# Decoder layer on one core: memory keys and values projected between the group norm's products, sample state stepped inside the recurrence, key work per chunk pair

**Profiler page.** How to read it: one execution, slowest core, us unless ns; L and a number is a source line. 1 busy time by engine, 2 the same in 40 slices (tenths; PEclk the granted TensorE clock), 3 DMA queues, 4 the chain that set the end, 5 groups by cost and what they waited for, 6 DMA issues and landing times.

```text
span 2741.8 us, 50335 instructions
## 1 busy us (share of the span) xinstructions
PE 2595.5 (95%) x20493; PEld 2491.2 (91%) x20493; DVE 1084.8 (40%) x1851; ACT 514.3 (19%) x1036; POOL 1098.4 (40%) x866
## 2 busy tenths in 40 slices
PE   5999999999999999699996989979999999999998
PEld 4999999999999997589972889978999999999997
DVE  6332133213361574665537451173533213321323
ACT  4110011001120313423333231032211001100102
POOL 3444444444454341222203536204444444444442
PEclk8999999999999999899986899999999999999999
DMA  3111111111132111000011324144111111111111
GB/s 113 46 46 47 49 46 46 46 46 46 38 116 60 43 39 43 3 3 3 3 70 35 108 60 139 61 173 143 54 46 46 46 46 46 46 48 49 46 39 73
DMA packets 221871, 154.78 MB, mean 56 GB/s; under 512 B 10967, under 2 KB 211249, under 8 KB 221114
## 3 DMA queue, kind: packets, MB, share of 16 engines
q1 hardware_dynamic: 218698, 136.95, 16.6%
q10 hardware_dynamic: 2576, 16.11, 1.5%
q0 software_dynamic: 480, 0.05, 0.0%
HBM read 138.99 MB, written 14.07 MB: 56 GB/s over the span
## 4 chain that ended last, share of the span: by engine, by line
PE 89%; DVE 4%; issue 3%; ACT 2%; DMA 1%; POOL 0%; SPq 0%; DVEq 0%; ACTq 0%; POOLq 0%
PE bank L384 25%; PE bank L386 25%; PE bank L385 25%; PE bank L1022 2%; PE bank L1050 1%; PE bank L1037 1%; PE bank L1066 1%; PE bank L1070 1%; DMA q_rep<-q_d 1%; PE bank L1091 1%; DVE s_junk L1881 1%; PE bank L1102 1%; PE bank L997 1%; PE bank L1093 1%; PE bank L1081 1%
## 5 line engine op out<-in xcount | busy, mean ns | idle before, releaser
L357 POOL TENSOR_TENSOR w_hi<-raw,cst 128x512 fp32r<-128x512 f32 (+1 forms) x366 | 464.6, 1270 | 1192.9 <-PE bank L386 1060.7
L384 PE MATMUL bank<-h_hi,w_lo 128*128 128x344 f32 (+1 forms) x2856 | 915.5, 321 | 8.9 <-issue 7.5
L386 PE MATMUL bank<-h_hi,w_hi 128*128 128x344 f32 (+1 forms) x2856 | 913.1, 320 | 0.0
L385 PE MATMUL bank<-h_lo,w_hi 128*128 128x344 f32 (+1 forms) x2856 | 912.7, 320 | 0.0
L384 PEld LDWEIGHTS bank<-h_hi,w_lo 128*128 128x128 f32 (+1 forms) x2856 | 536.1, 188 | 11.2 <-issue 9.2
L362 POOL TENSOR_TENSOR w_lo<-raw,w_hi 128x512 fp32r<-128x512 f32 (+1 forms) x398 | 519.3, 1305 | 64.8 <-ACT w_hi L354 35.1
L386 PEld LDWEIGHTS bank<-h_hi,w_hi 128*128 128x128 f32 (+1 forms) x2856 | 536.3, 188 | 1.1
L385 PEld LDWEIGHTS bank<-h_lo,w_hi 128*128 128x128 f32 (+1 forms) x2856 | 535.2, 187 | 1.7
L386 PE MATMUL bank<-hid_hi,w_hi 128*128 128x344 f32 x1056 | 337.3, 319 | 0.0
L384 PE MATMUL bank<-hid_hi,w_lo 128*128 128x344 f32 x1056 | 337.2, 319 | 0.0
L385 PE MATMUL bank<-hid_lo,w_hi 128*128 128x344 f32 x1056 | 337.1, 319 | 0.0
(11 more groups left out here) (308 smaller groups left out, 3024.3 us busy)
## 6 DMA issues: line engine op xcount, KB each, us to landing
raw<-in_ffn_gate SPq DMA_DIRECT2D x88, 256.0 KB, 2.9
raw<-in_ffn_up SPq DMA_DIRECT2D x88, 256.0 KB, 2.8
raw<-in_ffn_down SPq DMA_DIRECT2D x80, 256.0 KB, 2.8
raw<-in_w_in SPq DMA_DIRECT2D x44, 256.0 KB, 2.8
cache<-in_cache_mem_k SPq DMA_DIRECT2D x8, 1024.0 KB, 6.3
cache<-in_cache_mem_v SPq DMA_DIRECT2D x8, 1024.0 KB, 5.5
x_save<-x ACTq DMA_DIRECT2D x1, 4128.0 KB, 12.5
x<-x_save ACTq DMA_DIRECT2D x8, 516.0 KB, 6.5
```

The source lines that it names most:

```text
L357: nc.gpsimd.tensor_tensor(w_hi[part], raw[part], cst[:, C_ONE:C_ONE + 1, 0:ph["width"]].to_broadcast([P, nk, ph["width"]]), ALU.mult)\
L384: nc.tensor.matmul(out, b, hi, start=first, stop=False)
L385: nc.tensor.matmul(out, a, lo, start=False, stop=False)
L386: m = nc.tensor.matmul(out, a, hi, start=False, stop=last)
```

**Timings so far.**

| what | value |
|---|---|
| time, median of 3 | 2746.28 us (2745.47 to 2746.76) |
| profiled execution, its own time and its span | 2743.82 us, 2741.8 us |
| TensorE (PE) busy over the span | 2595.5 us (95%) |
| DVE, ACT, POOL busy over the span | 1084.8 (40%), 514.3 (19%), 1098.4 (40%) us |
| PE busy in 1396 to 1422 us | 24.18 of 26 us, granted clock 0.65 |
| PE busy in 1422 to 1443 us | 17.39 of 21 us, granted clock 0.78 |
| PE busy in 1443 to 1460 us | 5.11 of 17 us, granted clock 0.76 |
| PE busy in 1460 to 1493 us | 24.73 of 33 us, granted clock 0.50 |
| PE busy in 1493 to 1521 us | 20.40 of 28 us, granted clock 0.68 |
| PE busy in 1302 to 1336 us, a block of the recurrence | 33.88 of 34 us, DVE 17.63, granted clock 1.00 |

**Reference program.**

```python
def token_mix(h, ...):
    z = h @ w_in
    ...
    decay = jnp.exp(-jnp.exp(w_log))
    a = jax.nn.sigmoid(rwkv_a0 + ad @ rwkv_a2)
    g = jax.nn.sigmoid(gd) @ rwkv_g2
    kk = heads(k * rwkv_k_k)
    kk = kk * lax.rsqrt(jnp.maximum(jnp.sum(kk * kk, axis=-1, keepdims=True), 1e-24))
    k = k * (1.0 + (a - 1.0) * rwkv_k_a)
    new_state, o = rwkv7_scan(rwkv_state, rh, heads(decay), kh, vh, kk, heads(a))
    # S_t = S_{t-1} diag(w_t) + (S_{t-1} (-kk_t)) (kk_t * a_t)^T + v_t k_t^T ;  o_t = S_t r_t
    mu = jnp.mean(o, axis=-1, keepdims=True)
    var = jnp.mean(jnp.square(o - mu), axis=-1, keepdims=True)
    o = ((o - mu) * lax.rsqrt(var + GN_EPS)).reshape(...) * rwkv_gn_g + rwkv_gn_b
    bonus = (jnp.sum(rh * kh * rwkv_r_k, axis=-1, keepdims=True) * vh).reshape(...)
    yb = ((o + bonus) * g).astype(h.dtype)
    y = jnp.concatenate([ya, yb], axis=-1) @ w_out
    ...

def memory_kv(mem, mem_norm_g, w_k, w_v):
    m = rms_norm(mem, mem_norm_g)          # 256 rows of 1024
    return (m @ w_k).reshape(...), (m @ w_v).reshape(...)

def decoder_layer(x, mem_k, mem_v, ...):
    x = x + 0.5 * swiglu(rms_norm(x, ln_ffn1), ...)
    x = x + token_mix(rms_norm(x, ln_mix), ...)
    x = x + cross_attn(rms_norm(x, ln_xattn), mem_k, mem_v, xa_q, xa_o)
    x = x + 0.5 * swiglu(rms_norm(x, ln_ffn2), ...)
    return x, ...
```

**Change tried.**

- `memk` and `memv` come ahead of `wout`. Their 16 units are multiplied in the post stage, and after each unit a "slot" issues a few of the group norm's products; VectorE, ScalarE and GpSimd get matching slots. Keys and values of the memory are made in other buffers, written to memory, and brought back after `wout`.
- `xaq` follows `wout` directly and starts its products before the norm's scale is known.
- The samples' transposes, loads and six of nine VectorE steps move into blocks 1 to 6 of the recurrence. Their GpSimd steps go to VectorE.
- The key vectors are made one block at a time, one block ahead, with the per-row scalings on ScalarE; the squares of the first two pieces are taken during the last unit of the input projection.
- The gate's sigmoids move to the input projection; the bonus is made in place.

```diff
         win_a["peel"] = True
-        wo = kview(A["w_out"][0])
-        wout = phase("wout", 8, 8, lambda s, i: (wo, (2 * i + s) * P), y_hi, y_lo)
         xk, xv, xq, xo = (kview(A[n][0]) for n in ("xa_k", "xa_v", "xa_q", "xa_o"))
         MTOK = [(0, NMEM)]
         memk = phase("memk", 8, 8, lambda s, i: (xk, (2 * i + s) * P), mem_hi, mem_lo, toks=MTOK)
         memv = phase("memv", 8, 8, lambda s, i: (xv, (2 * i + s) * P), mem_hi, mem_lo, toks=MTOK)
+        wo = kview(A["w_out"][0])
+        wout = phase("wout", 8, 8, lambda s, i: (wo, (2 * i + s) * P), y_hi, y_lo)
         xaq = phase("xaq", 8, 8, lambda s, i: (xq, (2 * i + s) * P), h_hi, h_lo)
...
+                    if q == 14 and t == 0:
+                        square_scalar(act, 0)
+                        square_scalar(act, 1)
...
-                win_done(act)
-                act.wait_ge(S("shifted"), 45)
+                last = win_e["u0"] + 3
...
-            if j == 0:
-                dve.wait_ge(S("lora_ev"), 24)
+        def key_cols(m):
+            return slice(m * P, min(m * P + P, T))
+
+        def key_scalar(act, m):
+
+            c = key_cols(m)
+            w = c.stop - c.start
+            if m < 8:
+                act.wait_ge(S("BK_made"), 2 * m)
+            rate = rate_k if m < 8 else rate_s
             for ht in range(4):
-                link(nc.vector.scalar_tensor_tensor(out=nkk[:, ht, c], in0=z[:, 20 + ht, c],
-                                                    scalar=aux[:, 15 + ht:16 + ht], in1=nkk[:, ht, c],
-                                                    op0=ALU.mult, op1=ALU.mult), ht == 3)
+                nc.scalar.activation(rate[:, ht, 0:w], bvec[:, ht, c], ACT.Identity,
+                                     scale=v_col("rwkv_k_a", ht), bias=aux[:, 19 + ht:20 + ht])
+            act.wait_ge(S("kln"), 4 if m else 2)
             for ht in range(4):
-                tmp_k = k_tmp[min(j, 1)][:, 0:c.stop - c.start]
-                link(nc.vector.tensor_scalar(tmp_k, bvec[:, ht, c], 1.0, v_col("rwkv_k_a", ht),
-                                             ALU.subtract, ALU.mult))
-                link(nc.vector.scalar_tensor_tensor(out=z[:, 20 + ht, c], in0=tmp_k, scalar=1.0,
-                                                    in1=z[:, 20 + ht, c], op0=ALU.add, op1=ALU.mult))
+                i = nc.scalar.activation(nkk[:, ht, c], nkk[:, ht, c], ACT.Copy,
+                                         scale=aux[:, 15 + ht:16 + ht])
+            i.then_inc(S("key"), 1)
+
+        def key_vector(dve, m):
+
+            c = key_cols(m)
+            w = c.stop - c.start
+            dve.wait_ge(S("key"), m + 1 if m < 2 else 3 if m == 8 else m + 2)
+            link(nc.vector.tensor_tensor(nkk[:, :, c], z[:, 20:24, c], nkk[:, :, c], ALU.mult))
+            link(nc.vector.tensor_tensor(z[:, 20:24, c], z[:, 20:24, c], (rate_k if m < 8 else rate_s)[:, :, 0:w],
+                                         ALU.mult), False)
             link(nc.vector.scalar_tensor_tensor(out=bvec[:, :, c], in0=nkk[:, :, c], scalar=-1.0,
                                                 in1=bvec[:, :, c], op0=ALU.mult, op1=ALU.mult))
...
@@ -1133,6 +1155,8 @@
             for n in range(7):
                 m = n + 1
                 turn_tensor(pe, m)
+                if 1 <= n <= 3:
+                    sample_tensor(pe, n, 2 * n - 2)
                 x_tensor(pe, n, 0)
                 pair_tensor(pe, m)
                 u_tensor(pe, n, 0)
...
                 m = n + 1
                 vtok_scalar(act, m)
+                if 1 <= n <= 3:
+                    sample_scalar(act, 2 * n - 2)
...
                 u_scalar(act, n, 0)
                 if m < 7:
+                    key_scalar(act, m + 1)
...
-                out_scalar(act, 7, ck)
+            x_scalar(act, 7, 0)
+            u_scalar(act, 7, 0)
+            out_scalar(act, 7, 0)
+            mem_scalar_a(act)
+            x_scalar(act, 7, 1)
+            u_scalar(act, 7, 1)
...
                 delta_vector(dve, m, 1)
-                if n == 1:
-                    key_vector(dve, 2)
+                for step in {4: (0,), 5: (2,), 6: (5,)}.get(n, ()):
+                    sample_vector(dve, step)
                 delta_vector(dve, m, 2)
+                for step in {4: (1,), 5: (3,), 6: (6,)}.get(n, ()):
+                    sample_vector(dve, step)
                 if m < 7:
                     a_vector(dve, m + 1)
                 state_vector(dve, n, 1)
                 delta_vector(dve, m, 3)
+                if n == 5:
+                    sample_vector(dve, 4)
                 if m < 7:
                     r_vector(dve, m + 1)
                 else:
                     dve.wait_ge(S("rate"), 16)
                     bonus_vector(dve)
                 delta_vector(dve, m, 4)
-            for ck in (0, 1):
-                state_vector(dve, 7, ck)
+            state_vector(dve, 7, 0)
+            mem_vector_a(dve)
+            state_vector(dve, 7, 1)
+            sample_vector(dve, 7)
+            sample_vector(dve, 8)
 
...
 
+        def set_bank(i):
+            return bank[B_OUT + 1 - i % 2]
+
+        def sample_tensor(pe, n, i):
+
+            pe.wait_ge(S("out_ev"), 2 * n + i % 2)
+            for ht in range(4):
+                m = nc.tensor.transpose(set_bank(i)[0:NS, ht * P:(ht + 1) * P], SMP[i](ht), ident)
+            m.then_inc(S("smp_t"), 1)
+
+        def sample_scalar(act, i):
+            act.wait_ge(S("smp_t"), i + 1)
+            if i == 0:
+                act.wait_ge(S("state_stored"), 32)
+            nc.scalar.activation(smp_n[:, i, :], set_bank(i)[0:NS, :], ACT.Copy).then_inc(S("smp_a"), 1)
+
...
+            sp.wait_ge(S("out_t"), 14)
+            sp.dma_start(mem_n[:, :, :], A["mem_prompt"][0].rearrange("(m p) d -> p m d", p=P))\
+                .then_inc(S("mem_in"), 16)
...
+        def sample_vector(dve, step):
+
+            TT = nc.vector.tensor_tensor
+            if step == 0:
+                dve.wait_ge(S("smp_in"), 80)
+                link(TT(smp_t[:, :, :], smp_S[:, :, :], smp_over_v(1), ALU.mult))
+            elif step == 1:
+                link(nc.vector.tensor_reduce(smp_o[:, 0, :], smp_t[:, :, :], AX.X, ALU.add))
+            elif step == 2:
+                link(TT(smp_S[:, :, :], smp_S[:, :, :], smp_over_v(0), ALU.mult))
+            elif step == 3:
+                link(TT(smp_t[:, :, :], smp_over_k(smp_o[:, 0, :]), smp_over_v(2), ALU.mult))
+            elif step == 5:
+                link(TT(smp_t[:, :, :], smp_over_k(smp_v[:, 5, 0:32]), smp_over_v(3), ALU.mult))
+            elif step in (4, 6):
+                link(TT(smp_S[:, :, :], smp_S[:, :, :], smp_t[:, :, :], ALU.add))
+            elif step == 7:
+                link(TT(smp_t[:, :, :], smp_S[:, :, :], smp_over_v(4), ALU.mult))
+            else:
+                nc.vector.tensor_reduce(smp_o[:, 1, :], smp_t[:, :, :], AX.X, ALU.add)\
+                    .then_inc(S("smp_v"), 1)
...
+        def pair_of(u, first):
+            return [m for m in (2 * (u - first), 2 * (u - first) + 1) if 0 <= m < 12]
+
+        def tile_of(m):
+            return m % 4, tslice(m // 4)
+
+        def mean_tensor(pe, m):
+            ht, c = tile_of(m)
+            pe.wait_ge(S("gn_c"), max(m - 1, 0))
+            nc.tensor.matmul(bank[1 + m % 2][:, 0:344], cst[:, C_BLK, :], nkk[:, ht, c],
+                             start=True, stop=True).then_inc(S("gn_m"), 1)
+
+        def var_tensor(pe, m):
+            pe.wait_ge(S("gn_q"), m + 1)
+            pe.wait_ge(S("gn_l"), max(m - 1, 0))
+            nc.tensor.matmul(bank[4 + m % 2][:, 0:344], cst[:, C_BLK, :], gn_sq[:, m % 4, :],
+                             start=True, stop=True).then_inc(S("gn_v"), 1)
+
+        def bonus_tensor(pe, m):
+            ht, c = tile_of(m)
+            pe.wait_ge(S("bo2"), 4 + max(m - 1, 0))
+            nc.tensor.matmul(bank[6 + m % 2][:, 0:344], cst[:, C_BLK, :], z[:, 16 + ht, c],
+                             start=True, stop=True).then_inc(S("bo1"), 1)
+
+        def gate_tensor(pe, m):
+            ht, c = tile_of(m)
+            if m == 0:
+                pe.wait_ge(S("bo2"), 16)
+                pe.wait_ge(S("sgd"), 2)
+                pe.wait_ge(S("post_in"), 32)
+            pe.wait_ge(S("yb"), max(m - 1, 0))
+            nc.tensor.matmul(bank[6 + m % 2][:, 0:344], g2_w[:, 0, ht * P:(ht + 1) * P],
+                             z[:, 5, c], start=True, stop=False)
+            nc.tensor.matmul(bank[6 + m % 2][:, 0:344], g2_w[0:32, 1, ht * P:(ht + 1) * P],
+                             z[0:32, 6, c], start=False, stop=True).then_inc(S("g2"), 1)
 
         def post_tensor(pe):
             pe.wait_ge(S("state_made"), 16)
             pe.wait_ge(S("out_ev"), 16)
             for ht in range(4):
+                m = nc.tensor.transpose(bank[2][:, ht * P:(ht + 1) * P], st_T[:, 16 % 3, ht, :], ident)
             m.then_inc(S("smp_t"), 1)
+            mem_tensor_a(pe)
+            mean_tensor(pe, 0)
```

(216 more changed lines are left out.)

239 lines of the change are left out of this document (53 added, 186 removed).

**Forecast.** TensorE was taken to bound the kernel except in the post stage and behind wout; 166 us there becoming 112 (54 less), plus 4 less in the recurrence, gave 58 less: 2688 us, likeliest 2690, range 2674 to 2714 us.

**Effect.** Faster: a run takes 1.4% less time than it did.

The changed kernel takes 2708.63 us, the median of 4 runs (2705.98 to 2711.91), against 2746.2 us before (the median with a fourth run): a ratio of 0.9864, 95% interval 0.9847 to 0.9881, or 37.6 us less. Its runs spread over 6 us where the first four runs of the kernel before spread over 1.3 us; two later sets of seven runs of the kernel before spread over 4.9 and 5.9 us, so this difference in spread says little. The profiled execution took 2705.98 us, with a span of 2704.2 us.

The account below looks back on a forecast made before the run.

Parts of the forecast that it names:

- 49 us of products, 35 us of norm products and one stall of 8 us: Stage behind the recurrence: memory products at the measured pace, 60 norm products, one wait in slot 8; 92 us counted.
- The stall: Slot 8: a 5 us exponential and eight VectorE passes of 1.29 us, 15 us against 7 us of TensorE work: 8 us.
- The clock: Mixed stage of memory and norm products: may not keep full clock, so 2690 us likeliest instead of 2688 us.
- the head: Start of the stage behind the recurrence: last recurrence step, memory's transposes and split, first weights must arrive; 12 us.
- the transposes of keys and values: Behind the memory products: transposes stay at 6 us.
- the 2 us that were set against it: Start of xaq behind wout: 2 us counted in the 112 us expected after the change.
- The recurrence: Recurrence blocks: savings on key work, less the costs of sample transposes and VectorE's sample steps, net 4 us less.
- The key vectors: Recurrence: key chain from 1132.85 to 1143.88 us shrinks to about 2 us, 9 us less; a 3 us stall also goes.
- the third piece's stall: Block 1 of the recurrence: a stall of some 3 us goes.
- The sample transposes: Recurrence: moved onto TensorE there, they cost about 5 us.
- The sample steps: Recurrence: VectorE's steps for the samples leave 3 us exposed.
- The strongest way to end slower: Post stage: 16 slots each wait a round trip at half clock, 176 us instead of 92; 2774 us; slower: 0.04.

**Why the prediction's direction was right and its size too large.**

The prediction said 2690 us, a sum of 2688 and 2 us for a clock that may not stay full, in a range of 2674 to 2714 us. The time was 2708.63 us: inside the range, with 37.6 us gained where the sum had 58.

**The main cause of the gain** is the stage behind the recurrence. The norm, the memory products and their transposes took 99.4 + 54.8 us one behind the other and take 134.0 us together: 20.2 of the 37.6 us. Two runs say what this is made of. Moving the samples' state steps out of the stage gave about 12 us: with all nine VectorE steps put back behind the recurrence, the kernel took 2720.8 us. Interleaving the memory products with the group norm, the most visible part of the change, gave only about 8.5 us: with the norm's products first and the memory products behind them, and all else as changed, the kernel took 2717.1 us. Each of these two is uncertain by several us.

Closing the idle stretch behind the output projection gave another 12.7 us: with the memory's split and products moved ahead, and the query projection started before its norm's scale is known, the output and query projections together take 185.3 us instead of 105.6 + 92.4. The recurrence ended 5.2 us sooner. These two are read from the traces; no run took either change back. The shares overlap, too: the 12 us are already net of what the sample steps cost inside the recurrence, and so are the 5.2 us.

**The step that failed** is the term "49 us of products, 35 us of norm products and one stall of 8 us", 92 us from the first memory product to the last. It measured 110.6 us (1432.0 to 1542.6). Up to the ninth unit's gate products at 1483 us TensorE was full, as forecast. What was mis-sized:

- The stall. Eight VectorE passes were priced at 1.29 us each, the time of one alone. They took 6.95 + 11.03 = 18.0 us, while GpSimd subtracted from the same memory beside them, and TensorE waited 1.7 + 9.7 us instead of 8. With only GpSimd's long subtractions moved away, the second four took 6.82 us; that the rest comes from its shorter ones is read from the trace, where the one pass that ran before GpSimd started took 1.29 us. The Trainium skill, page SBUF — State Buffer, section on the two separate sides of SBUF, says that a VectorE instruction with two inputs in SBUF and a GpSimd instruction that reads SBUF take turns on a shared pair of ports, the loser waiting for the whole instruction. The traces agree: GpSimd's subtraction of 128x512 took 2.2 us there instead of 1.26. The turns were not total, though: from 1482.5 to 1497.9 us, 15.4 us, the two did work that at its prices alone (1.29, 1.26 and 2.4 us) makes some 18 us, an estimate. The kernel before already showed it in the same stage, where a VectorE pass of 128x344 took 7.76 us and ended 0.4 us after GpSimd's subtraction of 128x4128, where 0.58 us is its usual time.
- The clock. It is the largest part, some 10 us by estimate from the rows, where the prediction foresaw the risk and put 2 us on it. Behind the stall TensorE was full for 11 us at a granted clock of 0.50, or 1.2 GHz, which costs 5.5 us against 2.4 GHz. The unit of memory products ahead of it took 5.5 us instead of 3.1, and the first 7 us of the stage ran at 0.71, which costs 2 us.
- The slot rhythm. From slot 10 a slot took 7.16 us. The sum had 3.1 us of memory products and four gate products of 0.58 us, 5.4 us. The gate products, a 128-row and a 32-row one in turn, came every 0.77 us, 3.17 us per slot, and each slot has about 0.9 us in which TensorE waits for an evacuation and a gate multiplication that follow its own last product. The 0.57 us of the prediction was read from a row whose 570 ns are the mean of one record of the profile, half a product, at a mixed clock. That two records take 0.58 us at full clock is so in both traces for the mean and variance products, so for them the price was right, if by luck; for the gate products it was not: in the kernel before a 32-row product took 0.77 us at full clock as well (1503.58 to 1504.35 us).

The other terms: the head took 15.4 us instead of 12, because SyncE issues the first weights behind the samples' store, which waits for VectorE's last two sample steps; the transposes of keys and values took 8.0 us instead of 6. The idle stretch behind the output projection, 12 us, vanished as forecast, without the 2 us that were set against it.

**The recurrence** was near in its sum, 5.2 us for a forecast of 4. The key vectors gave 13.5 us for a forecast of 12: the second block's token copies come 8.7 us sooner (1155.73 to 1147.02), and the third piece's stall was worth 4.8 us, not 3. Against that stand 8.3 us for a forecast of 8, which is luck, as the forecast had no clock in it. The sample transposes cost 3.3 us, not 5. The sample steps cost 1.9 us where the forecast had 3, by one wait of TensorE for VectorE near 1354 us, but in the profiled run the clock fell for some 6 us behind it and cost 3.1 us more: -8.7 - 4.8 + 3.3 + 1.9 + 3.1 = -5.2.

**The strongest way to end slower**, slots that each wait a full round trip at half clock, did not happen in the changed kernel. It did, in part, when eight whole-row passes were cut into tiles ahead of the gate multiplications: slots of 14.2 us at a granted clock near 0.63, and 2732.8 us. With the same tiles behind the multiplications it was 2705.8 us. So that risk was 2.4 us of VectorE passes in each slot away.

Also argued and not borne out: that issuing eight loads ahead of ScalarE's copies of the keys costs their 4.9 us. With the loads issued behind the copies the kernel took 2712.3 us: the stores behind the loads then held up the output projection's first evacuation, and TensorE waited 3.6 us for it. Why the half clock lasts in some rhythms of slots and not in others was not settled.

**What to carry to other kernels.**

Filling an idle stage with dense products is worth the shorter of the two only if the stage's own chain does not grow: 48 us of products went into a chain with 75 us of its own, and the two together took 110.6 us. Price every VectorE pass with two operands in SBUF by a row in which GpSimd runs beside it, and look for one long outlier in the mean of a group before trusting it. Ask what each wait of TensorE does to the clock behind it, and put work of the next step behind, never ahead of, the one instruction that the next product waits for.

**What was not expected of the hardware.**

A wait of 1.7 us in an otherwise full stretch was followed by a lower clock in three of six profiles. All six profiles of kernels with the sample steps in place have that wait, from 1350 to 1358 us (6.3 of 8 us busy). The granted clock of the next 6 us differs. The windows of the changed kernel, and then of the one with GpSimd's subtractions moved, which has the same program up to there:

```profile
1358.00:1364.00 6.00, 6.00 (x84) 5.55 (x84) 2.04 (x4) 1.68 (x3) 0.59 (x1) 0.50 0.01 3
```

```profile
1358.00:1364.00 6.00, 6.00 (x112) 5.72 (x103) 3.38 (x7) 1.68 (x3) 3.72 (x3) 1.00 0.01 4
```

Of the six, three show the low clock there (0.50, 0.54, 0.58) and three the full one. With the sample steps behind the recurrence the wait is absent and the clock was 1.00. So the wait seems to be needed for the fall, but does not decide it.

In the first of the two the memory products started at 1432.0 us, in the second at 1426.4. About 3.2 us of that arise behind the wait. Another 2.1 us were there before it: from 1120 to 1146 us the granted clock was 0.83 in the first and 0.93 in the second, and the same three profiles are the lower ones there (0.80 to 0.85 against 0.93). What sets the two patterns apart was not found. The whole difference is nearly as large as the spread of the changed kernel's runs, and probably makes part of it; only profiled runs show it, so this was not tested.
